# Moving late adaLN products out of the first tile's attention and into its w_in products

### What does this kernel compute?

```python
def adaln(c, w_ada, b_ada):
    mod = jax.nn.silu(c) @ w_ada + b_ada          # w_ada: 1024 x 6144
    return jnp.split(mod[:, None, :], 6, axis=-1)

def layer(x, c, core, lw):
    ...
    sh1, sc1, gt1, sh2, sc2, gt2 = adaln(c, w_ada, b_ada)
    h = rmsnorm(x, g_norm1) * (1 + sc1) + sh1
    rq, rk, rv, rg, aq, ak, av = mixer_projections(h, w_in, g_qn, g_kn)   # h @ w_in
    o_ret, o_att, state = core(rq, rk, rv, aq, ak, av)                     # retention, windowed attention
    x = x + gt1 * mixer_output(o_ret, rg, o_att, g_ret, w_out)
    h2 = rmsnorm(x, g_norm2) * (1 + sc2) + sh2
    x = x + gt2 * peer(h2.reshape(Bx * L, D), w_pq, sub_keys, peer_u, peer_v).reshape(Bx, L, D)
```

### What does the change do?

Loads and products of late `w_ada` move forward: two loads are issued with each w_in product and two products stand between any two of them (12 in all), the last four products stand together behind the retention scores, and none is left in the heads. The first load group is one load longer; four w_out chunks and the store of the values, which stood between loads 11 and 12, now stand between loads 13 and 14. The amount of work is the same.

```diff
             spq.dma_start(ada_cT, a["cT"]).then_inc(s_acT, 16)
             ada_load(0)
+            ada_load(1)
             for n in range(1, NPROJ):
                 chunks(0, 4 * n, 4 * n + 4)
-                ada_load(n)
+                ada_load(2 * n)
+                ada_load(2 * n + 1)
                 if n == 1:
...
-            for u in range(NPROJ, ADA_LOADS - 4):
-                ada_load(u)
             chunks(0, NIN, NIN + 4)
             store_values(0)
-            for u in range(ADA_LOADS - 4, ADA_LOADS):
+            for u in range(2 * NPROJ, ADA_LOADS):
                 ada_load(u)
...
                         for n in range(NPROJ):
                             if t == 0 and n >= 1:
-                                ada_product(n - 1)
+                                ada_product(2 * n - 2)
+                                ada_product(2 * n - 1)
...
                     if t == 0:
-                        for u in range(NPROJ - 1, ADA_LOADS - 8):
+                        for u in range(2 * NPROJ - 2, ADA_LOADS):
                             ada_product(u)
...
                         if h <= H:
                             turn_probs(h - 1)
-                        if t == 0 and h <= H:
-                            ada_product(ADA_LOADS - 9 + h)
```

### What did one profiled run look like?

The page is one execution under the profiler, slowest core; times in us unless marked ns, Lnnn a source line. Parts: engine busy times, 40 slices in busy tenths (PEclk is TensorE's granted clock), DMA queues, the critical chain, the costliest instruction groups (busy, mean ns, idle before and its releaser), DMA issues.

```text
span 3314.8 us, 36555 instructions
## 1 busy us (share of the span) xinstructions
PE 2384.2 (72%) x12543; PEld 1733.6 (52%) x12543; DVE 2256.6 (68%) x5384; ACT 2048.5 (62%) x3445; POOL 1176.2 (35%) x1040
## 2 busy tenths in 40 slices
PE   7849677876757778877767678878767765677555
PEld 2325545555446555556456555557556554544453
DVE  1154766667688766678688666678678776776674
ACT  1235756559578665678568565668668665555563
POOL 0012334334344343334334333334333443333342
PEclk9769898998988788887877889988878887788778
DMA  9669999999999999999999999999999999999997
GB/s 351 251 248 373 388 415 411 414 417 393 419 416 400 419 414 415 415 402 419 418 413 364 411 411 415 415 411 401 419 416 380 400 421 393 412 383 417 420 419 309
DMA packets 232546, 1311.63 MB, mean 396 GB/s; under 512 B 29700, under 2 KB 30212, under 8 KB 96039
## 3 DMA queue, kind: packets, MB, share of 16 engines
q0 software_dynamic: 148608, 1082.20, 79.9%
q1 hardware_dynamic: 83750, 227.09, 17.9%
HBM read 1295.03 MB, written 14.16 MB: 395 GB/s over the span
## 4 chain that ended last, share of the span: by engine, by line
DMA 37%; PE 23%; ACT 18%; DVE 15%; issue 4%; POOL 2%; POOLq 0%; SPq 0%; DVEq 0%; PEldq 0%; ACTq 0%
DMA pr_ring<-uv,pr_expert 31%; PE pairA L1384 9%; ACT pr_ring L1004 9%; DVE pr_ring L1803 7%; PE pairS L1028 5%; PE pairS L1055 4%; DMA sb_w<-w_out 2%; ACT pr_act_h L1000 2%; POOL pr_ring L761 2%; ACT L997 2%; DMA sb_w<-w_pq 2%; PE bank L1028 2%; ACT L903 1%; ACT pr_sp L903 1%; ACT pr_act_h L997 1%
## 5 line engine op out<-in xcount | busy, mean ns | idle before, releaser
L761 POOL DMA_INDIRECT pr_ring<-uv,pr_expert x1024 | 1163.8, 1137 | 2067.5 <-PE pairA L1384 1757.1
L1384 PE MATMUL pairA<-sb_ident,pr_ring 128*128 128x128 f32 x8192 | 1284.9, 324 | 784.6 <-ACT pr_ring L1004 769.2
L1803 DVE CUSTOM_DVE_ANT_0 pr_ring<-pr_ring,pr_h 128x1024 f32<-128x1024 f32 x1024 | 1239.2, 1224 | 664.4 <-DMA pr_ring<-uv,pr_expert 654.1
L1384 PEld LDWEIGHTS pairA<-sb_ident,pr_ring 128*128 128x128 f32 x8192 | 1157.7, 169 | 983.7 <-ACT pr_ring L1004 907.5
L1004 ACT ACTIVATE pr_ring<-pr_ring,pr_act_h 128x1024 f32<-128x1024 f32 x1024 | 1120.2, 1141 | 16.7
L997 ACT ACTIVATE pr_act_h<-pr_dot 128x2 f32<-128x2 f32 x512 | 104.0, 203 | 947.0 <-DVE pr_dot L1803 945.6
L1028 PE MATMUL pairS<-sb_w,pr_hT 128*128 128x512 f32 x560 | 273.8, 619 | 8.8 <-ACT pr_hT L797 5.1
L1000 ACT ACTIVATE pr_act_h<-pr_act_h,pr_gate_h 128x1 f32<-128x1 f32 x1024 | 245.8, 287 | 16.8
L997 ACT ACT_TABLE_LOAD x134 | 171.9, 1283 | 12.4 <-DVE pr_dot L1803 10.1
L1028 PE MATMUL bank<-sb_w,pr_sp 128*128 128x512 f32 x336 | 157.9, 592 | 0.0
L1028 PEld LDWEIGHTS pairS<-sb_w,pr_hT 128*128 128x128 f32 x560 | 103.3, 200 | 103.7 <-issue 89.7
(11 more groups left out here) (323 smaller groups left out, 2037.0 us busy)
## 6 DMA issues: line engine op xcount, KB each, us to landing
sb_w<-w_in SPq DMA_DIRECT2D x140, 512.0 KB, 11.1
sb_w<-w_out SPq DMA_DIRECT2D x72, 512.0 KB, 10.6
sb_w<-w_pq SPq DMA_DIRECT2D x72, 512.0 KB, 12.2
pr_ring<-w_ada SPq DMA_DIRECT2D x16, 1024.0 KB, 8.3
pr_ring<-uv,pr_expert POOLq DMA_INDIRECT x1024, 13.0
ad_w<-w_ada SPq DMA_DIRECT2D x8, 1024.0 KB, 11.7
pr_rows<-h SPq DMA_DIRECT2D x10, 512.0 KB, 7.0
pr_sp<-x_all SPq DMA_DIRECT2D x8, 512.0 KB, 8.2
```

Of the source, the lines that this page charges most:

```text
L761: pool.indirect_dma_start(ring[r][:], None, a["uv"], bass.IndirectOffsetOnAxis(ap=index, axis=0)).then_inc(s_g[r], 16)
L1384: last = pe.matmul(psA[:, k * P:(k + 1) * P], ring[s % RING][:, D + k * P:D + (k + 1) * P], ident[:], start=(h == 0 and s == 0 and k % 4 = ...
L1803: last = dve.tensor_tensor_reduce(ring[r][:, 0:D], ring[r][:, 0:D], h2[t % 2][:], 1.0, 0.0, ALU.mult, ALU.add, dot[:, s:s + 1])
```

### How fast was the old version?

| what | value |
|---|---|
| time, median of 3 runs | 3318.9 us (3317.19 to 3329.76) |
| profiled execution's own time | 3316.59 us |
| its span | 3314.8 us |
| DMA over the span | mean 396 GB/s |
| mean granted TensorE clock | 0.847 of full |
| TensorE / VectorE / ScalarE / GpSimd busy | 72% / 68% / 62% / 35% |
| loads of late w_ada | 16 of 1024 KB |
| loads of w_in, all tiles | 140 of 512 KB |
| chain that ended last, by engine | DMA 37%, PE 23%, ACT 18%, DVE 15% |

### What happened to the run time?

The edit hardly moved the run time (+0.33%).

The changed kernel takes 3331.11 us (median of 12 runs, 3323.34 to 3337.79), the kernel before 3319.65 (12 runs, 3316.13 to 3329.76): a ratio of 1.0033, 95% interval 1.0022 to 1.0044. It is slower by about 11.5 us; the interval times 3319.65 is 7.3 to 14.6 us. The profiled executions have spans of 3333.0 and 3314.8 us. Their difference, 18.2 us, lies outside that interval, since single executions scatter by several us, so the spans are not compared.

A forecast was written before the change was run, and what follows sets the result against it. It took full DMA engines (42 to 125 us) and TensorE in the heads to bound tile 0's front. 19 us lost less 13 gained made 6 us slower than 3319.65: 3325 us predicted, range 3314 to 3334.

The forecast's parts named there:

- The front of tile 0 moves the end nearly one for one: Tile 0's front is alone on the chip, so a shift there moves the kernel's end by nearly the same time.
- Without products the heads gain 10 us, and the wait for the store 2.5: Tile 0's heads: about 1.9 us each instead of 3.38, some 10 us over seven rounds; second head's store wait, about 2.5.
- The retention output starts 19 us later: Tile 0, behind the retention scores: all sixteen loads must land first, so it starts near 120.4 us instead of 101.13.
- the sixteenth load's landing: Late w_ada loads in tile 0's front: the sixteenth lands at about 119.5 us, against about 122.5 in the kernel before.
- 19 lost, 13 gained, 6 us slower: Tile 0's front: 19 us lost by the later retention output, 13 gained in heads and store wait, net 6 us slower.
- The DMA engines are full already, so two loads only stretch the w_in products: Tile 0's w_in products: two loads per product instead of one, 4 MB at 385 GB/s, make a round 10.9 us.
- The faster rival: Tile 0's front: loads land about 10 us earlier, shorter heads count in full, about 3314 us; no chance of its own given.

### Why was the prediction right in direction and range, and low by half in size?

The main cause of the slowdown: the change puts the last four late adaLN products in TensorE's program order between the retention scores and the retention output of tile 0, and there they wait for the last two 1 MB loads of `w_ada`, which SyncE issued only from 108.36 us on, behind four w_out chunks (what it would give to issue them ahead of the chunks was not tried). The retention output began at 121.49 us where it had begun at 101.13; from 115 to 125 us VectorE and ScalarE did nothing (0.00 us busy), since what they do next waits for it. The proof is the run that moved only these four products behind the first head's scores: with every load as in the changed kernel it took 3315.86 us against 3320.4 before (ratio 0.9981, interval 0.9967 to 0.9995), where the changed kernel is at 1.0033 (1.0022 to 1.0044). In that run the retention output began at 111.21 us: 10.08 of the 20.36 us are the w_in products, stretched by the second load beside each, and the shorter heads pay for these; the other 10.28 came with the four products and their wait. Conversely, all ten remaining products put between the retention scores and the retention output, with the old order of loads, gave 3332.13 us (1.0041), so the doubled loads are not needed for the loss.

- "The front of tile 0 moves the end nearly one for one": it held to within about 3 us. The first gather moved by +9.58 us and the time by +11.5 (7.3 to 14.6). With the four products behind the first head's scores it moved by -1.26 us and the median by -4.5 (the interval is -11.0 to -1.7), with the wait filled with five extra products by +6.06 and +5.1, with the old loads and all ten remaining products ahead of the retention output by +12.85 and +11.7.
- "Without products the heads gain 10 us, and the wait for the store 2.5": the sum held. The heads went from 3.38 to 1.55 us each (estimated 1.9), which gave 11.24 us, and up to the first head's values 2.47 us came back: 13.7 us against the 13 of the forecast. That the 2.47 are the store's is not shown: in the kernel before, a late product also held TensorE there from 112.67 to 114.50 us, and no run parts the two.
- "The retention output starts 19 us later": it held, 20.36 us. The forecast put the sixteenth load's landing near 119.5; its product began at 119.66, released by that load. That it came so close is luck. The forecast read the landing in the kernel before as 122.5 us, but there the load was issued at 118.66 and took 6.3 us to land, so it landed at about 125; and the forecast took 3 us off, where 5.3 came. The two errors cancel.
- The step that failed by its size is the sum "19 lost, 13 gained, 6 us slower": it let TensorE come out of the wait at full speed (0.9 us for the sixteenth product, nothing more for the retention output). The granted clock was 1.00 while the twelve products ran among the w_in products and 0.50 from 115 to 125 us, half of full, or 1.2 GHz in place of 2.4. At that clock the sixteenth product took 1.90 us in place of 1.05, and retention output to first head's scores 5.31 in place of 2.82. With idle time in the wait filled by products of no use the clock stayed at 1.00 and the first gather came at 218.72 us in place of 222.24; that is 6.06 us after the kernel before, the 6 of the forecast. The missing term is 3.5 us: 0.74 up to the start of the retention output, 2.5 in it, the rest behind it. The Trainium skill, in "TensorE: Matmul & The Clock Gate", Part 1, says of this clock that "the default state is throttled, and activity releases the throttle"; the two traces agree, 0.50 with the wait left empty and 1.00 with it filled.
- "The DMA engines are full already, so two loads only stretch the w_in products": the stretch came (the last w_in product began at 100.06 us, before at 88.17), but the premise was too simple. At nearly the same busy share the engines moved 366 GB/s over 42 to 95 us in the kernel before (share 1.00), 359 with the old loads and all ten remaining products ahead of the retention output (0.99), each with one late load for each w_in product, and 404 with two (1.03). So the new order does bring the weights in sooner: 38 GB/s more over these 53 us is 2 MB, or some 5 us (an estimate from these rates), about what the sixteenth load gained. With the old order and the ten products there, the retention output came only at 126.07 us.
- The faster rival ("the loads land 10 us earlier") did not come about: the rate did rise, but the last load released its product only at 119.66 us.

The remaining difference between +9.58 us at the first gather and +11.5 in the time is inside the interval and was not pursued.

### What carries over to other kernels?

Work that has been made to wait for a transfer needs a place in the engine's order behind everything that does not: here the same four products, with the same loads, made the kernel 0.33% slower than before when they stood ahead of the retention output, and left it 0.19% faster behind the first head's scores. Count a wait on TensorE at more than its length when the clock falls in it; look at the granted clock of the stretch that follows, and at which work stands there: with two late products behind the wait the retention output took 5.31 us, with four behind a longer wait 2.82. And a stretch that TensorE does not fill any more (the heads, 3.38 to 1.55 us each) is a gain only as far as it begins no later.

### What did the runs show of the hardware that had not been expected?

A DMA busy share of 1.0 does not say that no more bytes can be moved: over 42 to 95 us it was 1.00 at 366 GB/s in the kernel before and 1.03 at 404 in the changed one, with the same chunks of w_in and a different number of 1 MB loads of `w_ada` between them. Why the mix moves faster was not tried.

The wait that dropped the clock was short: TensorE had been at 1.00 through products 13 and 14 (16 matmul records in 1.90 us from 111.16), stood idle for 4.12 us, and ran the fifteenth at half clock (8 records in 1.90 us). It was still at 0.50 through the retention output and the heads (115 to 138 us). In the run with all ten remaining products ahead of the retention output the four products behind a wait of 6.89 us also ran at half clock, and the granted clock was back at 1.00 for the retention output (126.07 to 128.90 us).
